# Shift products, early gate products, attention-first output and GpSimd low halves in a hybrid block

**Trace summary.** The page is one execution under the profiler, slowest core; times in us unless marked ns, Lnnn a source line. Parts: engine busy times, 40 slices in busy tenths (PEclk is TensorE's granted clock), DMA queues, the critical chain, the costliest instruction groups (busy, mean ns, idle before and its releaser), DMA issues.

```text
span 517.8 us, 8269 instructions; the slowest of 8 cores (515.3 to 517.8 us)
## 1 busy us (share of the span) xinstructions
PE 455.5 (88%) x3108; PEld 404.4 (78%) x3108; DVE 349.4 (67%) x599; ACT 272.1 (53%) x524; POOL 137.6 (27%) x75
## 2 busy tenths in 40 slices
PE   6599189899699899999678959899999999999993
PEld 4367168898588677876468848899999999999992
DVE  2766466754788988888653872676667667698533
ACT  1714474971575576574514554465666566544420
POOL 1044503000000000000210630355545554463432
PEclk9799589999799899999779989899999999999997
DMA  8974393361464566563840730455565566669902
GB/s 214 341 273 159 125 274 136 112 204 41 135 232 157 204 250 211 199 241 122 283 166 0 235 91 2 157 154 178 186 192 185 172 184 189 193 206 295 311 7 81
DMA packets 26215, 91.86 MB, mean 177 GB/s; under 512 B 3136, under 2 KB 4416, under 8 KB 26048
## 3 DMA queue, kind: packets, MB, share of 16 engines
q1 hardware_dynamic: 26176, 91.35, 54.5%
HBM read 90.29 MB, written 1.05 MB: 176 GB/s over the span
## 4 chain that ended last, share of the span: by engine, by line
PE 56%; DVE 24%; ACT 9%; issue 5%; DMA 3%; SPq 1%; POOL 1%; DVEq 0%; ACTq 0%; POOLq 0%
PE ps L497 35%; PE ps L754 9%; DVE stage L1104 6%; PE ps L481 3%; DMA KEPT_X<-xc 3%; DVE ring L1117 2%; DVE ring L1133 2%; PE ps L515 2%; PE ps L628 1%; DVE pFI L1280 1%; DVE WP L1125 1%; ACT ring L811 1%; PE ps L736 1%; ACT ring L788 1%; DVE SM L1315 1%
## 5 line engine op out<-in xcount | busy, mean ns | idle before, releaser
L406 POOL TENSOR_TENSOR ring<-stage,ring 128x1024 fp32r<-128x1024 f32 x36 | 104.0, 2889 | 303.0 <-ACT ring L788 302.6
L497 PE MATMUL ps<-H,ring 128*128 128x258 f32 (+2 forms) x1296 | 165.3, 290 | 7.7 <-DVE H L1450 4.1
L497 PEld LDWEIGHTS ps<-H,ring 128*128 128x128 f32 x1296 | 163.0, 192 | 9.6 <-issue 8.8
L481 PE MATMUL ps<-WP,ring 128*128 128x512 f32 x408 | 100.8, 404 | 3.2 <-DVE WP L1125 3.2
L788 ACT ACTIVATE ring<-stage 128x1024 fp32r<-128x1024 f32 x84 | 85.7, 1050 | 31.1 <-DMA stage<-wu 12.8
L481 PEld LDWEIGHTS ps<-WP,ring 128*128 128x128 f32 x408 | 77.7, 194 | 21.7 <-issue 5.0
L1117 DVE TENSOR_TENSOR ring<-stage,ring 128x1024 fp32r<-128x1024 f32 x48 | 64.5, 1344 | 19.8 <-ACT ring L788 15.7
L754 PE MATMUL ps<-HID,ring 128*128 128x256 f32 x528 | 64.2, 283 | 0.9 <-DVE HID L1478 0.5
L754 PEld LDWEIGHTS ps<-HID,ring 128*128 128x128 f32 x528 | 63.6, 192 | 1.5 <-DVE HID L1478 0.7
L1104 DVE SCALAR_TENSOR_TENSOR stage<-stage,CT 128x1024 f32<-128x1024 f32 x32 | 44.7, 1397 | 3.6 <-DMA stage<-wada 1.6
L1058 ACT ACTIVATE cv<-ps,PARS 128x256 f32<-128x256 f32 x44 | 24.2, 557 | 33.8 <-PE ps L497 33.8
(11 more groups left out here) (234 smaller groups left out, 580.5 us busy)
## 6 DMA issues: line engine op xcount, KB each, us to landing
stage<-wu SPq DMA_DIRECT2D x86, 512.0 KB, 4.8
stage<-wada SPq DMA_DIRECT2D x48, 512.0 KB, 5.0
stage<-xc SPq DMA_DIRECT2D x13, 512.0 KB, 4.7
stage<-xt SPq DMA_DIRECT2D x13, 512.0 KB, 4.8
W<-wfi SPq DMA_DIRECT2D x4, 512.0 KB, 16.4
KEPT_X<-xc SPq DMA_DIRECT2D x3, 512.0 KB, 10.5
XR<-xr SPq DMA_DIRECT2D x1, 1032.0 KB, 10.1
out<-M SPq DMA_DIRECT2D x4, 256.0 KB, 2.4
```

What stands on the lines that cost most here:

```text
L406: pool.tensor_tensor(lo, raw(it), hi.bitcast(fp32), ALU.subtract).then_inc(s["lo_p"], 1)
L481: ins = mm(ps[:, bank(it), :], x[:, a, k, :], WP[:, z, k, :], start=(k == 0 and not a and not z), stop=(k == KD - 1 and z == 1))
L497: ins = mm(ps[:, bank(it), 0:n], w[:, a, k, :], rhs(z, k), start=(k == 0 and not a and not z), stop=(k == KD - 1 and z == 1))
```

**Timings so far.**

| what | value |
|---|---|
| median of 3 runs | 521.35 us (520.88 to 553.82) |
| profiled execution, its own time | 520.32 us |
| span of its slowest core | 517.8 us (cores: 515.3 to 517.8) |
| TensorE busy | 455.5 us (88%) |
| VectorE busy | 349.4 us (67%) |
| ScalarE busy | 272.1 us (53%) |
| GpSimd busy | 137.6 us (27%) |
| mean granted clock | 0.935 to 0.946 |
| chain that ended last, by engine | PE 56%, DVE 24%, ACT 9%, issue 5%, DMA 3% |

**Reference program.**

```python
c_act = jax.nn.silu(c)
mod = c_act @ w_ada[l] + b_ada[l]
sh1, sc1, gt1, sh2, sc2, gt2 = jnp.split(mod[:, None, :], 6, axis=-1)
h = rms_norm(x, g_pre_mix[l]) * (1.0 + sc1) + sh1
hq, hf, hi, hgate, pv, aq, ak, av = jnp.split(h @ w_in[l], IN_SPLITS, axis=-1)
o_a = hgrn2_mixer(hq, hf, hi, hgate, lb_all[l], hg_norm[l])   # gated linear recurrence over all earlier tokens
o_b = pool_mixer(pv, pool_w[l], pool_scale[l])                # causal means over 2, 4, 8, 16 tokens
o_c = sink_swa_attention(aq, ak, av, attn_sinks[l])           # window of 128, sink logits
mix = jnp.concatenate([o_a, o_b, o_c], axis=-1) @ w_out[l]
x = x + gt1 * rms_norm(mix, g_post_mix[l])
h = rms_norm(x, g_pre_ffn[l]) * (1.0 + sc2) + sh2
y = conv_ffn(h, w_up[l], conv_w[l], conv_b[l], w_down[l])
x = x + gt2 * rms_norm(y, g_post_ffn[l])
```

**Patch.** The two shift products that GpSimd made (ScalarE summing their rows) go to VectorE with the other six. In the front the four kept pieces are loaded ahead of the second pair of scale rows, and ScalarE's copies are reordered to match. Four products of the first gate are loaded around the first streamed pieces and made between the last input units' low halves, and the slots' shares are cut to the other twenty. Take, softplus and logs of the first past piece are issued ahead of the slots. Of the streamed pieces 12, 14 and 16 the low half is made on GpSimd. Of the output's first three units the attention part (four of eight parts) is issued ahead of the intra-chunk and state products' end.

```diff
--- before.py
+++ after.py
@@ -68,17 +68,18 @@
 
 ADA_SCALE, ADA_SHIFT = list(range(KD, 2 * KD)), list(range(KD))
 ADA_LATER, ADA_LAST = list(range(2 * KD, 5 * KD)), list(range(5 * KD, 6 * KD))
-SHIFT_ON_POOL = (1, 3)
-ADA_SLOTS = (1, 1, 1, 1, 2, 2, 2, 2, 2, 2, 2, 2, 2, 2)
-assert sum(ADA_SLOTS) == len(ADA_LATER)
+ADA_EARLY = 4
+ADA_SLOTS = (1, 1, 1, 1, 1, 2, 2, 2, 1, 2, 2, 1, 2, 1)
+assert ADA_EARLY + sum(ADA_SLOTS) == len(ADA_LATER)
 GATE_AFTER = {u: ADA_LAST[(u - U_DOWN - 4) // 2] if (u - U_DOWN - 4) // 2 < KD else None for u in range(U_DOWN + 4, UNITS)}
-ada_of_slot = lambda i: ADA_LATER[sum(ADA_SLOTS[:i]):sum(ADA_SLOTS[:i + 1])] if i < len(ADA_SLOTS) else []
-
-
-ORDER = [("ada", 8), ("ada", 9), ("f", 0), ("m", 0), ("m", 1), ("ada", 10), ("ada", 11), ("m", 2), ("m", 3), ("f", 1),
+ada_of_slot = lambda i: ADA_LATER[ADA_EARLY + sum(ADA_SLOTS[:i]):ADA_EARLY + sum(ADA_SLOTS[:i + 1])]
+
+
+ORDER = [("ada", 8), ("ada", 9), ("m", 0), ("m", 1), ("f", 0), ("m", 2), ("m", 3), ("ada", 10), ("ada", 11), ("f", 1),
          ("ada", 12), ("ada", 13), ("f", 2), ("ada", 14), ("ada", 15), ("f", 3), ("ada", 0), ("ada", 1), ("w", 0),
          ("ada", 2), ("ada", 3), ("w", 1), ("ada", 4), ("ada", 5), ("ada", 6), ("ada", 7)]
-ORDER += [("w", 2), ("w", 3), ("c", 0)] + [("w", u) for u in range(4, U_OUT)] + [("x", KEPT), ("x", KEPT + 1)]
+ORDER += [("w", 2), ("w", 3), ("c", 0)] + [("w", u) for u in range(4, U_OUT)] + [("ada", i) for i in ADA_LATER[:2]] + [("x", KEPT)]
+ORDER += [("ada", i) for i in ADA_LATER[2:ADA_EARLY]] + [("x", KEPT + 1)]
 for _i in range(PAST):
     ORDER += [("x", KEPT + _i + 2)] if KEPT + _i + 2 < PIECES else []
     ORDER += [("t", KEPT + _i)] if KEPT + _i < PIECES else []
@@ -270,7 +271,7 @@
         names = ["params", "con_loaded", "ident_loaded", "xr_loaded", "stored"]
         names += [f"load{i}" for i in range(STAGE)] + [f"free{i}" for i in range(STAGE)] + [f"bank{i}" for i in range(6)]
         names += [f"fi_loaded{i}" for i in range(4)] + [f"kept{i}" for i in range(KEPT)]
-        names += """c_exp c_rep c_mm ct_ready mod_done mod_p mod_a ab_ready sh_ready sh_rep consts zr_zero aq_zero fi_hi fi_lo bias_mm bias_ready hi_x hi_w lo_x lo_y lo_v lo_p split_done
+        names += """c_exp c_rep c_mm ct_ready mod_done ab_ready sh_ready sh_rep consts zr_zero aq_zero fi_hi fi_lo bias_mm bias_ready hi_x hi_w lo_x lo_y lo_q lo_v lo_p split_done
           sq_done r_done act_steps dve_steps pool_steps sq_x stat_mm rb_ready r_mm xn_ready h_hi h_ready
           f_main i_main f_tr f_copied sp_ready lk_ready k_ready b_ready bexp kdd kdexp q_evac q_exp qk_ready qe_ready kg_ready
           kg_tr kdt_ready dst_mm ds_ready state_ready lev_sub lev_exp z_ready level_mm level_taken
@@ -332,6 +333,12 @@
 
         def lo_done(u):
             return s["lo_p" if lo_on_pool(u) else "lo_v"], lo_count[u]
+
+        def piece_on_pool(p):
+            return p > KEPT + 6 and p % 2 == 0
+
+        def low_count(p):
+            return sum(piece_on_pool(q) == piece_on_pool(p) for q in range(KEPT, p + 1))
 
         pcol = lambda n: PARS[:, PAR[n]]
         ccol = lambda n: CONS[:, CON[n]]
@@ -407,21 +414,13 @@
                 pool.wait_ge(s["lo_p"], lo_count[u])
                 pool.sem_inc(*freed(it))
 
-            def modulated(i):
-                it = ("ada", i)
-                pool.wait_ge(*load_done(it))
-                pool.tensor_tensor(raw(it), raw(it), CT[:], ALU.mult).then_inc(s["mod_p"], 1)
-
             pool.wait_ge(s["rb_ready"], 1)
             for p in range(KEPT):
                 at_ = kept_columns(p)
                 n = at_.stop - at_.start
                 pool.tensor_tensor(XM[:, :, at_], kept(p), RB[:, at_].unsqueeze(1).to_broadcast([P, KD, n]), ALU.mult)\
                     .then_inc(s["xn_ready"], 1)
-            pool.wait_ge(s["ct_ready"], 1)
-            modulated(SHIFT_ON_POOL[0])
             low(0)
-            modulated(SHIFT_ON_POOL[1])
             low(1)
             pool.wait_ge(s["bias_mm"], 1)
             pool.memset(ZR[:], 0.0).then_inc(s["zr_zero"], 1)
@@ -436,6 +435,14 @@
             pool.wait_ge(s["con_loaded"], 16 * 5)
             step(pool.tensor_tensor(TRI[:, 0, :], ccol("newer"), ccol("ident"), ALU.add))
             pool.tensor_tensor(TRI[:, 1, :], ones[:], TRI[:, 0, :], ALU.subtract).then_inc(s["tri"], 1)
+            for p in range(KEPT, PIECES):
+                if piece_on_pool(p):
+                    it = ("x", p)
+                    hi, lo = halves_of(it)
+                    pool.wait_ge(s["hi_x"], p + 1)
+                    pool.tensor_tensor(lo, raw(it), hi.bitcast(fp32), ALU.subtract).then_inc(s["lo_q"], 1)
+                    pool.wait_ge(s["lo_q"], low_count(p))
+                    pool.sem_inc(*freed(it))
             for u in range(U_OUT, U_UP):
                 if lo_on_pool(u):
                     low(u)
@@ -472,7 +479,7 @@
                     if p < KEPT:
                         pe.wait_ge(s["lo_x"], p + 1)
                     else:
-                        pe.wait_ge(s["lo_y"], p - KEPT + 1)
+                        pe.wait_ge(s["lo_q" if piece_on_pool(p) else "lo_y"], low_count(p))
                 x = split_of(it)
                 for k in ks:
                     if p == 0:
@@ -623,7 +630,7 @@
                         pe.wait_ge(s["r_done"], 3)
                     in_unit(u, s["h_ready"] if u == 0 else None, range(2 * g, 2 * g + 2))
             pe.wait_ge(s["sh_rep"], 1)
-            pe.wait_ge(s["mod_done"], 2 * KD - len(SHIFT_ON_POOL))
+            pe.wait_ge(s["mod_done"], 2 * KD)
             for k in range(KD):
                 ins = mm(ps[:, 7, :], SHB[:, k, :], W32[:, k, :], start=(k == 0), stop=(k == KD - 1))
             ins.then_inc(s["bias_mm"], 1)
@@ -697,6 +704,14 @@
             pe.wait_ge(s["pba"], PAST)
             mm(ps[:, 4, 0:EXT], PW[:, 0, :], PV[:, 0, ext], start=True, stop=True).then_inc(s["pool_mm"], 1)
             mm(ps[:, 6, 0:EXT], PW[:, 1, :], PV[:, 1, ext], start=True, stop=True).then_inc(s["pool_mm"], 1)
+
+            def mixed(z, k):
+                k = MIX_ORDER[k]
+                return MIXB[:, z, k, :] if k < 4 else MIXA[:, z, k - 4, :]
+
+            pe.wait_ge(s["att_ready"], 2 * NC)
+            for o in range(PV_BANK + 1):
+                unit(U_OUT + o, mixed, EXT, ks=range(4))
             pe.wait_ge(s["intra_mm"], 1)
             pe.wait_ge(s["qe_ready"], 1)
             for n in range(NC):
@@ -706,10 +721,6 @@
                              T1[:, j, n * CH:n * CH + CH], start=False, stop=(n >= NC - 2 and j == 1))
             ins.then_inc(s["o_mm"], 1)
 
-            def mixed(z, k):
-                k = MIX_ORDER[k]
-                return MIXB[:, z, k, :] if k < 4 else MIXA[:, z, k - 4, :]
-
             def summed_last(of, acc, bank_, n):
 
                 to = ps[:, bank_[0], bank_[1]:bank_[1] + n]
@@ -718,10 +729,9 @@
                 pe.wait_ge(s[of + "_sq"], KD)
                 mm(to, ones[:], tmp[:, (KD - 1) % 3, 0:n], start=False, stop=True).then_inc(s[of + "_stat"], 1)
 
-            pe.wait_ge(s["att_ready"], 2 * NC)
             pe.wait_ge(s["mix_ready"], 2)
             for o in range(EARLY):
-                unit(U_OUT + o, mixed, EXT, ks=range(KD - 2))
+                unit(U_OUT + o, mixed, EXT, ks=range(4 if o <= PV_BANK else 0, KD - 2))
                 if o == 0:
                     pe.wait_ge(s["o_sq"], 2)
                     pe.wait_ge(s["o_gated"], 2)
@@ -816,14 +826,6 @@
                 for k in (2 * g, 2 * g + 1):
                     act.activation(WP[:, 0, k, :], W32[:, k, :], ACT.Copy, scale=AB[:, 0, 0, k:k + 1]).then_inc(s["fi_hi"], 1)
 
-            def summed(n):
-
-                it = ("ada", SHIFT_ON_POOL[n])
-                act.wait_ge(s["mod_p"], n + 1)
-                act.activation(raw(it), raw(it), ACT.Copy, accum_out=MOD[:, it[1]:it[1] + 1]).then_inc(s["mod_a"], 1)
-                act.wait_ge(s["mod_a"], n + 1)
-                act.sem_inc(*freed(it))
-
             def h_high(g):
                 act.wait_ge(s["sh_ready"], g + 1)
                 act.wait_ge(s["xn_ready"], KEPT)
@@ -837,29 +839,36 @@
             act.wait_ge(s["c_mm"], 1)
             act.activation(CT[:].rearrange("p (b n) -> p b n", b=2), ps[:, 6:8, :], ACT.Copy).then_inc(s["ct_ready"], 1)
             high_kept(0)
+            high_kept(1)
             fi_high(0)
-            for p in range(1, KEPT):
-                high_kept(p)
+            high_kept(2)
+            high_kept(3)
             fi_high(1)
+            fi_high(2)
             act.wait_ge(s["stat_mm"], 1)
             inv_rms(ps[:, 5, 0:KWIN], KWIN, D, RB[:], "rb_ready")
-            fi_high(2)
             fi_high(3)
             act.wait_ge(s["r_mm"], 1)
             act.activation(rsp[:, 0:2], ps[:, 5, KWIN:KWIN + 2], ACT.Copy).then_inc(s["r_done"], 1)
             act.activation(rsp[0:CH, 2:3], ps[0:CH, 5, KWIN + 2:KWIN + 3], ACT.Copy).then_inc(s["r_done"], 1)
```

(87 more changed lines are left out.)

**After the run.** Change in run time: -3.5%.

The changed kernel took 502.9 us (median of 4 runs, 501.49 to 504.29) where the kernel before took 521.56 us (median of 4, 520.88 to 553.82): a ratio of 0.9646, 95% interval 0.9603 to 0.9689, so faster by 3.1 to 4.0%. A later comparison of the same two kernels gave 504.07 us and a ratio of 0.9673 (0.9642 to 0.9704).

What follows compares the result with a forecast made beforehand. It took three stretches to set the end in turn: TensorE's wait for H, VectorE's products and low halves in the slots, and the output. 8 + 5.5 + 1 = 14.5 us, less something, gave 13 us: 508 us, range 501 to 517.

Steps and rivals of the forecast that it cites:

- waits that surface elsewhere: Whole kernel: an allowance for new waits, taking the summed gain from 14.5 us to 13 us.
- The output term: Output: 36 matmuls move ahead, pushing the state products 2 to 4 us later; 1 us of gain counted.
- the slots' term: Past slots: 3.5 us from four products fewer and about 2 us from slot 0's lost wait, 5.5 us together.
- a part put at nothing: Past slots: three low halves on GpSimd take 1.24 us each off VectorE, which pays about 1.5 us each back.
- The front: Front: H whole some 6 us sooner with all shift products on VectorE, 2 us from earlier kept pieces; about 8 us.
- The way from the front to the slots: Behind the front: TensorE is busy throughout, so the front should give about 8 us.
- The early take, softplus and logs of the first past piece: Slot 0 of the past: the wait for these operations goes, about 2 us.
- The four gate products moved ahead: Past slots: four lose one product each, 4 x 1.25 us, 3.5 us counted, as TensorE's own work is not far below.

**Why the prediction was right, and which terms were off.**

It forecast 508 us, in a range of 501 to 517, from a gain of 8 us in the front, 5.5 us in the slots and 1 us at the output, less 1.5 us for waits that surface elsewhere. It came out at 502.9 us, a gain of 18.5 us in place of 13. The direction and the places were right. The output term was far too small and stood on a wrong reason, and the slots' term came near partly by luck, as a part put at nothing was a loss that hid how small the other two were.

**Main cause.** The change takes waits out of three stretches that each stand on the path: the front is 8.6 us shorter, the slots of the past 6.5 us, the output projection 4.8 us, by marks in the chain of waits, as medians of all eight cores. VectorE's busy time hardly moved, 349.4 to 348.2 us. The greatest single part is the shift products: with those two alone put back on GpSimd, VectorE stood 8.6 us once more for ScalarE's sum, and the bias product started 7.0 us later.

**The front, forecast 8 us, measured 8.6.** Six were given to the shift products and two to the earlier kept pieces; with the shift products put back on GpSimd 7.0 us were gone, which leaves 1.6 us for the rest. What limits the front now differs between cores: on the slowest a transfer of w_ada's rows stands in the chain ahead of the last shift product, but VectorE waits only 1.1 us for such rows; on core 0 the chain runs over VectorE's products alone.

**The way from the front to the slots: this step did not hold on every core.** The forecast passed the front's gain on because TensorE was said to be busy throughout behind it. It is not: in both kernels it stands 1.9 to 2.1 us for ScalarE's copies, from 94 us before and from 85 us after on the slowest cores. Before, it went on at the upper clock level on all eight cores (96 matmuls in 11.43 us). After, the granted clock fell to 0.50 behind this hole on three of eight cores, the same matmuls took 12.7 to 13.0 us, and the stretch took 54.6 us in place of 53.0. Those three are the slowest cores. Between the slowest core before and after, the front is 9.0 us shorter, and 7.5 us of that are left at the slots' start. In a second execution of the changed kernel it was five of eight cores. Why the clock falls on some cores and not on others is open.

**The slots, forecast 5.5 us, measured 6.5.** Three parts, each off; what was measured of them makes 6.0 us:
- The early take, softplus and logs of the first past piece were put at 2 us and made 3.5 us by the traces. They were only read, not undone. The forecast counted the wait in the first slot, and that was 2.43 us; but the take (0.74 us) and the logs (0.43 us) leave the slot with it. Before, the take, three ScalarE operations, ScalarE's high copy and VectorE's low half stood one behind another from 127.43 to 131.81 us.
- The four gate products moved ahead were put at 3.5 of their 5.0 us, TensorE being taken for a limit close by. Put back, they cost 4.3 us (slots of 120.66 us in place of 116.37). VectorE's sum sets these slots almost alone.
- The three low halves on GpSimd were put at nothing and cost 1.8 us: with them back on VectorE the slots took 114.56 us in place of 116.35. The forecast took the 1.24 us off VectorE as won and about 1.5 us of stretched neighbours as the price of each. The price was lower, 2.6 us for all three, but next to nothing was won: the low half ran while VectorE would otherwise wait for ScalarE's exponentials, and without it that wait grew by 3.7 us over three slots, just what the halves had taken. One of the stretched operations is a sum of 128x2 elements, which went from 0.15 to 1.07 us beside GpSimd's operation. The Trainium skill's page "GPSIMD Engine Reference" (Key points) says that GpSimd shares its SBUF interfaces with VectorE and contends with VectorE instructions that have two SBUF inputs. The 1.07 us agrees in kind. Its table (Engine selection) puts GpSimd at about twice VectorE's time for elementwise work on two inputs, and 2.38 us against 1.23 us agrees.

**The output, forecast 1 us, measured 4.8: the step that failed.** The forecast said that 36 early matmuls would push the state products 2 to 4 us later, and that norm and gating hang on them. The first half held: from the last slots' decay products to the state products it took 12.8 us before (249.37 to 262.19 us) and 15.7 us after (235.09 to 250.81 us), 2.9 us more. The second half was wrong on two counts.
- It priced the early matmuls at the low clock, from twelve that took 2.92 us. Before, TensorE stood idle for 1.42 us ahead of the state products and 1.42 us behind them, and the granted clock was 0.50 from 266 to 270 us, where those twelve ran. With the early products ahead of the state products neither hole is left, and the clock is 1.00 from 246 to 250.5 us. Twelve matmuls without any use, put in each of these holes with the old order kept, brought the next 18 from 4.21 to 2.30 us and the stretch from 36.6 to 34.8 us. So it was the holes that cost the clock, and its part is 1.8 us. The Trainium skill's page "TensorE: Matmul & The Clock Gate" (What's actually happening) says that a throttled clock is the default and that activity releases it; the filled holes agree.
- It left out that the norm sums stand behind the first output unit in TensorE's queue. Before, 18 matmuls (4.4 us) and a wait of 1.4 us lay between the state products' end and the norm sums: 265.36 to 270.78 us, 5.4 us. After, it is 253.00 to 254.59 us, 1.6 us, as twelve of the 18 were done. So the norm sums start sooner after the state products than before, by 3.8 us, which is more than the 2.9 us of delay. That TensorE's queue was what held them shows in VectorE's gating, which they wait for: before it ended at 267.5 us, 3.3 us ahead of the norm sums, after at 254.5 us, right ahead of them. The 24 early matmuls of the other two units then are also missing behind it. With the old order put back the stretch is 4.1 us longer; this part is the 2.3 us that the filled holes don't explain, and was read by subtraction.

**What stays open.** Up to the run of 72 output matmuls the medians give 19.6 us and the slowest cores 19.1 us (286.67 to 267.58 us), the whole kernel 18.5 us (521.35 to 502.9 us). On the slowest cores what follows, the rest of the output and the MLP, which the change doesn't touch, took 231.1 us before and 232.1 us after; why was not looked into. About 0.7 us of the output's gain is not made by its order, and about 0.5 us of the slots' gain has no part that was measured.

**What to carry to other kernels.**

Before taking an operation off a busy engine, look at what that engine does next: if it then waits for another engine, the operation stood in the wait for free, and moving it only makes the wait visible. If TensorE has work without open dependencies (here the attention part of the output), issue it in the holes ahead of the serial products: there is then less to do behind them, what depends on them comes sooner, and here the clock stayed up. Price matmuls in such a move at the clock that they will see once the holes are filled, not at the one that the holes caused. Where a value that passes through three engines is on the path, the engine that waits for it may make it itself in less time: here two products of about 1.25 us took the place of a wait of 8.6 us. And before passing a gain on through a stage where TensorE is "busy throughout", look for its holes and read every core: a median of eight hid 1.5 us on the three slowest.

**What the runs showed of the hardware.**

- Behind two holes of 1.4 and 1.0 us, with 3.6 us of small state products (64 columns) between them, the output's first 18 matmuls ran at the lower clock level (4.21 us); with both holes filled they ran at the upper (2.30 us).
- Behind one hole of 1.9 to 2.1 us in the input units the granted clock stayed at 1.00 on all eight cores of the kernel before and fell to 0.50 for about 3 us on three and on five of eight cores in two executions of the changed kernel (96 matmuls in 11.4 or 12.5 to 13.0 us).
- A VectorE sum of 128x2 elements took 1.07 us in place of 0.15 us while GpSimd made a two-input operation of 128x1024 elements (2.38 us), and ended when that did.
- From one set of runs to another the mean granted clock of the kernel before was 0.935 to 0.946 or 0.884 to 0.938, and it took 521.35 or 532.24 us, while the length of the slots, where VectorE is the limit, agreed within 0.1 us (116.35 and 116.37 us against 116.38 us with the changed slots). What made the clocks differ is not shown.
